# Token loads and attention steps moved in the slot tables of a hybrid decoder layer, and the last tile's final norm in halves of 512 columns

## Chip, cores and metric

One Trainium2 chip, all 8 cores, one launch. Each core handles one of eight prompt sequences and 16 of 128 single-token samples; the cores do not talk to each other. The metric is the device time in microseconds of the slowest core. TensorE is called PE, VectorE DVE, ScalarE ACT, GpSimd POOL; SP is the engine that issues most transfers.

## What is computed

One decoder layer and a final norm, for a prompt of 2048 tokens a core (x) and for the samples:

```
z  = rmsnorm(x) @ w_in                     # columns: xr | gr | q | k | v
rec = scan(conv4(xr), gates) * gelu(gr)    # RG-LRU, a linear recurrence over the tokens
att = window_attention(q, k, v, sinks)     # this block of 128 tokens and the one before
h  = x + concat(rmsnorm(rec), rmsnorm(att)) @ w_out
y  = h + (silu(hn @ w_gate) * (hn @ w_up)) @ w_down     # hn = rmsnorm(h)
out = rmsnorm(y)
```

The model width is 1024, the FFN width 2816, and there are 8 heads of 64 with 2 KV heads.

## The kernel before

**Tiles and stages.** The prompt is cut in 4 tiles of 512 tokens (u = 0 to 3), each of 4 blocks of 128 tokens (s). Stage t runs the FFN of tile t on PE, and between its pieces the front half of tile u = t + 1: norm 1, input projection, RG-LRU, attention, output projection, norm 2. A stage has 68 slots. Slot j ends with piece j of the FFN: in each half of 34, 22 gate and up pieces (8 matmuls of 128x512 each, line 637) and 12 down-projection pieces (line 666). Everything else of a slot is emitted before its FFN piece. Stage -1 has only a front half, stage 3 only an FFN.

**What sets the order.** `timetable(t)` takes the table `STARTS[t]` (the start slots of the steps, by kind, for the four blocks, or for eight pairs of block and heads, `att`), adds stage offsets, sorts by slot, and every engine walks the same list and emits its own share. Each engine then executes its instructions strictly in that order, and waits on semaphores. So one number in `STARTS` moves instructions on up to five engines.

**Weights.** FFN weights are 68 units of 256 KB. `WF` holds 9 (`NW`). In stage 0 POOL loads every unit from the f32 weights (line 1346), and SP stores the even ones as bf16 to a scratch tensor `wf_scr` (line 1390, `store(g)`, in slot g); in stage 1 POOL loads and SP stores the odd ones and SP reloads the even ones from scratch (line 1386); later all come from scratch. A buffer is loaded again only when PE is through with it, and, if it is being kept, when its store has landed. In stage 0 that makes POOL's load in slot g + 1 wait for SP's store of slot g. In stage 1 it makes SP's own load in slot g + 1 wait for SP's own store of slot g.

**Token loads.** Norm 1 of tiles 2 and 3 reads its block of tokens from one buffer, `XSTG`, 512 KB, filled by SP (line 1461, step `xstg`). SP waits there until DVE has normalized the block before (`xn`, line 996). ACT squares the block (line 796), POOL makes the power -1/2 (lines 1271 and 1274), DVE scales it, PE transposes it, ACT copies it. A token load of stage t is emitted three slots ahead of `n1` for its block. I write XSTG(2,1) for tile 2, block 1.

**Attention.** `att` step 0 is the score matmuls on PE (line 570), step 1 the masked maxima on DVE (line 1078, four of them), step 2 the exponentials on ACT (line 871). POOL adds the sink (line 1322), on which ACT's small exponential (line 877) waits. In stages 0 and 1 PE transposes and ACT copies (`PTS`, line 884); in stage 2, where u = 3, SP transposes by a DMA (line 1473). Then PE multiplies by V (line 584) and DVE divides (lines 1097 to 1106). `tail` and `wout` follow (transposes at line 593, the output projection at line 606).

**The end.** In stage 3 the last down-projection column half is done block after block (11 matmuls each, line 655). After each block DVE adds (line 1141), ACT squares 1024 columns (line 796), POOL makes the power, DVE scales (line 988) and SP stores 512 KB (line 1440). At the end SP waits for these stores.

## Time and profile before

| what | value |
|---|---|
| time, median of 3 runs | 807.18 us (807.13 to 807.26) |
| time of the profiled execution | 811.1 us |
| span of its slowest core, core 1 | 809.6 us |
| spans of all cores | 795.4 to 809.6 us |
| PE busy, DVE busy, ACT busy, POOL busy | 90%, 56%, 44%, 24% |
| mean granted clock of PE | 0.966 of full speed on core 1 |
| share of the 16 DMA engines, from page part 3 | 43.3% SP's queue, 22.9% POOL's |

The stages start on core 1 near 121 us (stage 0), 318 us (stage 1), 515 us (stage 2) and 683 us (stage 3). A busy share tells nothing of one stage; the idle time ahead of an instruction, in brackets in the rows below, does, together with the name of what released it.

### The profile page before, as it was taken

How to read it: one execution, taken by the hardware profiler on the slowest of the kernel's cores; microseconds unless marked ns; L12 is line 12 of the kernel's file. 1: busy time of each engine (PE TensorE's matmuls, PEld its weight loads, DVE VectorE, ACT ScalarE, POOL GpSimd, SP SyncE). 2: the span in 40 equal slices, each digit the busy share in tenths (PEclk: the TensorE clock that was granted, in tenths of full speed). 3: DMA queues.
4: the chain of work that ended last, by engine and by line, in shares of the span. 5: the costliest groups of instructions: out<-in, count | busy, mean ns of one | idle time of the engine just before them, and what ended most of it. 6: DMA issues, size and time to landing. Idle time of an engine off the chain costs nothing.

```text
span 809.6 us, 14869 instructions; the slowest of 8 cores (795.4 to 809.6 us)
## 1 busy us (share of the span) xinstructions
PE 728.5 (90%) x4650; PEld 359.6 (44%) x4650; DVE 456.2 (56%) x915; ACT 358.0 (44%) x654; POOL 193.2 (24%) x376
## 2 busy tenths in 40 slices
PE   1876499999999899999895999999889999999994
PEld 1432345555444455454452555544334444444441
DVE  3687853677476363566462565476756654623433
ACT  4386645574725352483643353257633332210102
POOL 3062620242363241213161122022131011100001
PEclk9997789999999999999997999999999999999998
DMA  8996240778999977399765575457656666745432
GB/s 233 303 239 144 77 119 15 125 146 138 227 161 214 195 126 185 64 243 229 178 125 143 144 187 142 142 174 241 157 157 168 132 138 167 256 137 172 148 116 104
DMA packets 74012, 131.76 MB, mean 163 GB/s; under 512 B 20320, under 2 KB 23552, under 8 KB 73776
## 3 DMA queue, kind: packets, MB, share of 16 engines
q1 hardware_dynamic: 59104, 104.99, 43.3%
q0 software_dynamic: 14832, 25.83, 22.9%
q8 instruction: 39, 0.64, 0.3%
q14 instruction: 37, 0.30, 0.1%
HBM read 127.48 MB, written 28.12 MB: 192 GB/s over the span
## 4 chain that ended last, share of the span: by engine, by line
PE 74%; DMA 7%; DVE 6%; issue 6%; ACT 3%; POOL 2%; SPq 1%; DVEq 0%; POOLq 0%; ACTq 0%
PE FB L637 33%; PE FB L666 14%; PE MB L495 7%; PE MB L606 6%; DMA wf_scr<-WF 4%; PE FB L495 2%; DMA RES<-w_in 2%; PE FB L655 1%; DMA XSTG<-xp 1%; PE MB L487 1%; DVE XC L1046 1%; PE MB L617 1%; DVE MB L1078 1%; PE FB L606 1%; PE MB L576 1%
## 5 line engine op out<-in xcount | busy, mean ns | idle before, releaser
L637 PE MATMUL FB<-XT,WF 128*128 128x512 bf16 x1408 | 323.0, 382 | 0.0
L637 PEld LDWEIGHTS FB<-XT,WF 128*128 128x128 bf16 x1408 | 134.8, 98 | 159.4 <-issue 8.2
L666 PE MATMUL FB<-WF,FFT 128*128 128x512 bf16 x660 | 151.6, 379 | 3.7 <-DVE RES L1141 3.1
L1132 DVE SCALAR_TENSOR_TENSOR TH<-TH,FB 128x512 f32<-128x512 f32 x88 | 60.3, 685 | 110.7 <-PE FB L637 105.0
L903 ACT ACTIVATE TH<-FB 128x512 f32<-128x512 f32 x88 | 52.6, 598 | 157.7 <-PE FB L637 155.4
L1346 POOL DMA_DIRECT2D WF<-w_ffn x102 | 57.6, 568 | 198.4 <-PE FB L637 72.7
L666 PEld LDWEIGHTS FB<-WF,FFT 128*128 128x128 bf16 x660 | 61.8, 98 | 75.4 <-issue 7.9
L495 PE MATMUL MB<-XT,WIN 128*128 128x512 bf16 x328 | 78.5, 385 | 0.0
L1141 DVE TENSOR_TENSOR RES<-FB,RES 128x512 f32<-128x512 f32 x64 | 42.4, 691 | 60.4 <-PE FB L666 55.4
L1271 POOL TENSOR_SCALAR SM<-SM 128x1 f32<-128x1 f32 (+1 forms) x68 | 18.1, 266 | 236.8 <-ACT JUNK L796 221.9
L1134 DVE SCALAR_TENSOR_TENSOR FFT<-FB,TH 128x512 bf16<-128x512 f32 x88 | 60.9, 692 | 9.4
L796 ACT ACTIVATE JUNK<-RES 128x1024 bf16<-128x1024 f32 x36 | 38.0, 1054 | 52.8 <-DVE RES L1141 28.1
L871 ACT ACTIVATE P<-MB,SM 128x256 bf16<-128x256 f32 x112 | 44.2, 476 | 23.1 <-DVE SM L1078 18.0
L495 PEld LDWEIGHTS MB<-XT,WIN 128*128 128x128 bf16 x328 | 31.6, 99 | 35.7 <-issue 1.6
L1078 DVE CUSTOM_DVE_ANT_0 MB<-MB,MASK,NSINK 128x256 f32<-128x256 f32 x96 | 40.9, 487 | 6.3 <-PE MB L570 6.3
L1274 POOL TENSOR_TENSOR SM<-SM,PW 128x1 f32<-128x1 f32 (+1 forms) x68 | 41.3, 607 | 10.1
L1046 DVE SCALAR_TENSOR_TENSOR XC<-XR,COLS,XC 128x512 f32<-128x512 f32 x48 | 36.1, 752 | 5.2
L804 ACT COPY XT<-MB 128x1024 bf16<-128x1024 bf16 x24 | 24.1, 1010 | 28.4 <-PE MB L487 28.4
L1123 DVE SCALAR_TENSOR_TENSOR RES<-MB,SM,RES 128x512 f32<-128x512 f32 x28 | 20.8, 750 | 25.6 <-PE MB L606 25.6
L1322 POOL TENSOR_TENSOR SM<-SM,COLS 128x4 f32<-128x4 f32 x32 | 11.2, 350 | 92.1 <-DVE SM L1078 66.0
L487 PE MATMUL MB<-IDB,XN 128*128 128x128 bf16 (+1 forms) x200 | 16.4, 231 | 16.4 <-DVE XN L996 16.4
L606 PE MATMUL MB<-WOUT,REC 128*128 128x512 bf16 x112 | 30.4, 396 | 0.5 <-ACT XT L804 0.5
(252 smaller groups left out, 861.2 us busy)
## 6 DMA issues: line engine op xcount, KB each, us to landing
WF<-wf_scr SPq DMA_DIRECT2D x162, 256.0 KB, 3.0
WF<-w_ffn POOLq DMA_DIRECT2D x94, 256.0 KB, 6.7
wf_scr<-WF SPq DMA_DIRECT2D x64, 256.0 KB, 6.6
RES<-xp SPq DMA_DIRECT2D x16, 512.0 KB, 6.8
y_p<-RES SPq DMA_DIRECT2D x16, 512.0 KB, 4.7
RES<-w_in SPq DMA_DIRECT2D x14, 512.0 KB, 7.9
XSTG<-xp SPq DMA_DIRECT2D x9, 512.0 KB, 7.9
RES<-w_out SPq DMA_DIRECT2D x8, 512.0 KB, 6.3
```

The source lines that it names most:

```text
L495: ins = e.matmul(ps[:, :], WIN[:, ch, c, :], XT1[:, c, :], start=(c == 0), stop=(c == 7))
L606: ins = e.matmul(ps[:, :], x, WOUT[:, c, dh * 512:(dh + 1) * 512], start=(c == 0), stop=(c == 7))
L637: ins = e.matmul(FB[ib][:, :], w, XT2[:, c, :], start=(c == 0), stop=(c == 7))
L666: ins = e.matmul(FB[s][:, :], FFT[:, fl * 512 + s * 128:fl * 512 + (s + 1) * 128], w, start=(fl == 0), stop=(fl == HF - 1))
L871: e.activation(P[m % 2][:, hc * 256:(hc + 1) * 256], MB.of(("sc", u, m, hc // 2))[:, (hc % 2) * 256:(hc % 2 + 1) * 256], AF.Exp, bias=SM[: ...
L903: e.activation(TH[:, f % 2, :], FB[2 * fl % 4][:, :], AF.Tanh, scale=0.5).then_inc(*done("th", t, f))
L1046: e.scalar_tensor_tensor(xc[:, :], xr[:, j:j + 512], cw(j), xc[:, :], ALU.mult, ALU.add).then_inc(*done("conv", u, c, j))
L1078: e.tensor_tensor_reduce(sc, sc, MASK[:, 0, :], scale=-1.0, scalar=NSINK[:, 4 * cp + hc:4 * cp + hc + 1], op0=ALU.add, op1=ALU.min, accum_ ...
L1132: e.scalar_tensor_tensor(TH[:, f % 2, :], TH[:, f % 2, :], 1.0, FB[(2 * fl + 1) % 4][:, :], ALU.add, ALU.mult).then_inc(*done("thu", t, f))
L1134: e.scalar_tensor_tensor(FFT[:, fl * 512:(fl + 1) * 512], FB[2 * fl % 4][:, :], 0.5, TH[:, f % 2, :], ALU.mult, ALU.mult).then_inc(*done(" ...
L1141: e.tensor_tensor(x, FB[s][:, :], x, ALU.add).then_inc(*done("add", t, h, dh, s))
L1346: e.dma_start(out=WF[:, n % NW, 0:width(n)], in_=wf_d[n % UNITS, :, 0:width(n)]).then_inc(*landed(*unit_landed(n)))
```

## The change

Five edits. (1) The token loads get start slots of their own, `xstg`, in place of "three slots ahead of n1". (2) Norm 1 of tile 2 (stage 0) moves from slots 35, 40, 46, 57 to 35, 42, 49, 57, that of tile 3 (stage 1) from 28, 38, 50, 56 to 28, 37, 47, 56. (3) In stage 2 the attention steps 1, 2 and 3 move from slots 17, 20, 27 to 15, 21, 26. (4) For the last tile's final norm, ACT squares columns 0 to 511 early, in slots 64 to 67, and columns 512 to 1023 after the last add; POOL adds the two sums; DVE scales in two instructions. (5) SP stores the first half of the columns, ACT the second.

```
-               "wout": (42, 47, 51, 62), "n2": (55, 55, 56, 63), "n1": (35, 40, 46, 57),
+               "wout": (42, 47, 51, 62), "n2": (55, 55, 56, 63), "n1": (35, 42, 49, 57), "xstg": (32, 38, 46, 53),
...
-               "n1": (28, 38, 50, 56), "xres": (12, 13, 14, 15)},
-          2: {"kv": 0, "q": 1, "rg": (4, 16), "rstat": 31, "att": (10, 17, 20, 27, 32, 37, 42, 46),
+               "n1": (28, 37, 47, 56), "xstg": (24, 31, 40, 50), "xres": (12, 13, 14, 15)},
+          2: {"kv": 0, "q": 1, "rg": (4, 16), "rstat": 31, "att": (10, 15, 21, 26, 32, 37, 42, 46),
...
+    if t == NT - 1:
+        for s in range(4):
+            task(64 + s, 1, "fhalf", s)
...
-                task(at["n1"][s] - 3 if u else XSTG_SLOT, 1, "xstg", u + 1, s)
+                task(at["xstg"][s] if u else XSTG_SLOT, 1, "xstg", u + 1, s)
...
+        def fhalf(k, s):
+            act.wait_ge(*after("add", NT - 1, 1, 0, s))
+            act.wait_ge(*latest("sq"))
+            e.activation(JUNK[:, 0:512], RES[(NT - 1) % 2][:, s, 0:512], AF.Square, accum_out=SM[:, 16 + s:17 + s]).then_inc(*done("sq", "fh", s))
...
+                if kind == "f" and u == NT - 1:
+                    e.activation(JUNK[:, 512:1024], src[:, 512:1024], AF.Square, accum_out=SM[:, 84 + s:85 + s]).then_inc(*done("sq", kind, u, s))
...
+            if k == 4 and kind == "f" and u == NT - 1:
+                act.wait_ge(*after("y", kind, u, s))
+                e.dma_start(out=yp_d[u * TT + s * 128:u * TT + (s + 1) * 128, 512:1024], in_=src[:, 512:1024]).then_inc(*landed(f"o_z{s}", u))
...
+                    e.scalar_tensor_tensor(src[:, 0:512], src[:, 0:512], SM[:, ro:ro + 1], GB[:, g, 0:512], ALU.mult, ALU.mult).then_inc(*done("y0", kind, u, s))
+                    e.scalar_tensor_tensor(src[:, 512:1024], src[:, 512:1024], SM[:, ro:ro + 1], GB[:, g, 512:1024], ALU.mult, ALU.mult).then_inc(*done("y", kind, u, s))
...
+                    e.tensor_tensor(SM[:, so:so + 1], SM[:, so:so + 1], SM[:, 84 + s:85 + s], ALU.add).then_inc(*done("fsum", s))
...
+            if k == 4 and kind == "f" and u == NT - 1:
+                sp.wait_ge(*after("y0", "f", u, s))
+                e.dma_start(out=yp_d[u * TT + s * 128:u * TT + (s + 1) * 128, 0:512], in_=RES[u % 2][:, s, 0:512]).then_inc(*landed(f"o_y{s}", u))
```

First place: SP's queue in stage 0. The rows are the stores of weight units (`wf_scr<-WF`), the token loads XSTG(2,1), (2,2) and (2,3), and the load of a residual block. Before:

```order
L1461 DMA XSTG<-xp 128x1024
L1454 DMA RES<-xp 128x1024
L1390 DMA wf_scr<-WF 128x1024 x3
L1461 DMA XSTG<-xp 128x1024
L1390 DMA wf_scr<-WF 128x1024 x5
L1461 DMA XSTG<-xp 128x1024
```

and now:

```order
L1485 DMA XSTG<-xp 128x1024
L1478 DMA RES<-xp 128x1024
L1411 DMA wf_scr<-WF 128x1024 x4
L1485 DMA XSTG<-xp 128x1024
L1411 DMA wf_scr<-WF 128x1024 x4
L1485 DMA XSTG<-xp 128x1024
```

The store of unit 44 now stands ahead of XSTG(2,2); the block whose `xn` that load waits for is normalized in slot 45 and no longer in 43. XSTG(2,3) keeps its place among the stores, but the `xn` it waits for moves from slot 49 to 52.

Second place: SP's queue in stage 1, from XSTG(3,0) to XSTG(3,1). Stores and loads of weight units alternate. Before, from XSTG(3,0) on:

```order
L1461 DMA XSTG<-xp 128x1024
L1390 DMA wf_scr<-WF 128x1024
L1386 DMA WF<-wf_scr 128x1024
L1390 DMA wf_scr<-WF 128x512
L1386 DMA WF<-wf_scr 128x1024
L1390 DMA wf_scr<-WF 128x1024
L1386 DMA WF<-wf_scr 128x1024
L1390 DMA wf_scr<-WF 128x1024
L1386 DMA WF<-wf_scr 128x1024
L1390 DMA wf_scr<-WF 128x512
L1386 DMA WF<-wf_scr 128x1024
L1461 DMA XSTG<-xp 128x1024
```

and now:

```order
L1485 DMA XSTG<-xp 128x1024
L1407 DMA WF<-wf_scr 128x1024
L1411 DMA wf_scr<-WF 128x1024
L1407 DMA WF<-wf_scr 128x1024
L1411 DMA wf_scr<-WF 128x512
L1407 DMA WF<-wf_scr 128x1024
L1411 DMA wf_scr<-WF 128x1024
L1407 DMA WF<-wf_scr 128x1024
L1485 DMA XSTG<-xp 128x1024
```

XSTG(3,1) has passed two stores and two loads of weight units.

Third place: DVE's queue in stage 2, slots 27 and 28. `RES<-FB,RES` are the adds of the FFN's first column half, `TI<-XR,HCAR,TI` is the recurrence scan, the rows at 1097 to 1106 divide the attention output of step 2, and an `ISA MB,SM` row with the row behind it is one of the four maxima of step 3. Before (of the four maxima one pair is shown):

```order
L1141 TENSOR_TENSOR RES<-FB,RES 128x512 x2
L1057 SCALAR_TENSOR_TENSOR TI<-XR,HCAR,TI 128x512
L1097 TENSOR_TENSOR SM<-MB,SM 128x4
L1099 RECIPROCAL SM<-SM 128x4
L1106 TENSOR_TENSOR O_1<-MB,SM 128x2x2x64
L1078 ISA MB,SM<-MB,MASK,NSINK 128x256
L1078 ISA SM 128x1
...
L1141 TENSOR_TENSOR RES<-FB,RES 128x512 x2
```

and now, the four maxima ahead of these rows:

```order
L1159 TENSOR_TENSOR RES<-FB,RES 128x512 x2
L1075 SCALAR_TENSOR_TENSOR TI<-XR,HCAR,TI 128x512
L1159 TENSOR_TENSOR RES<-FB,RES 128x512 x2
L1075 SCALAR_TENSOR_TENSOR TI<-XR,HCAR,TI 128x512
L1115 TENSOR_TENSOR SM<-MB,SM 128x4
```

Between the two pairs of adds only the scan is left; the division and the four maxima are out of it.

## Rows read from the trace of the kernel before

**Rows 1.** The list of cores: span and mean granted PE clock.
```profile
core 1: 809.6 us, clock 0.966
...
core 5: 803.1 us, clock 0.957
...
core 7: 805.4 us, clock 0.970
```
**Rows 2.** Timeline of PE, core 1: start us, us, instructions, idle before and releaser.
```profile
122.21 1.95 PE L509 MATMUL FB<-WIN,XT 128*128 128x128 bf16 x32
...
320.94 1.22 PE L509 MATMUL MB<-WIN,XT 128*128 128x128 bf16 x19
...
437.34 0.59 PE L593 MATMUL MB<-IDB,O 128*128 128x128 bf16 x4 [9.95 <-ACT PTS L884]
...
517.76 1.45 PE L509 MATMUL MB<-WIN,XT 128*128 128x128 bf16 x23
...
575.09 0.40 PE L570 MATMUL MB<-KT,QB 64*128 64x256 bf16 x4 [1.80 <-ACT P L871]
...
582.22 1.02 PE L666 MATMUL FB<-WF,FFT 128*128 128x512 bf16 x4 [0.58 <-DVE FFT L1134]
...
599.35 3.61 PE L666 MATMUL FB<-WF,FFT 128*128 128x512 bf16 x16 [3.09 <-DVE RES L1141]
```
**Rows 3.** Timeline of PE, core 2: the same projection (line 509) in three stages.
```profile
121.30 1.89 PE L509 MATMUL FB<-WIN,XT 128*128 128x128 bf16 x31
...
316.01 1.95 PE L509 MATMUL MB<-WIN,XT 128*128 128x128 bf16 x32
...
501.85 1.95 PE L509 MATMUL MB<-WIN,XT 128*128 128x128 bf16 x32
```
**Rows 4.** The chain that ended last, core 1, stage 1: start us, us, what.
```profile
417.13 7.79 DMA wf_scr<-WF
...
425.41 9.60 DMA XSTG<-xp
```
**Rows 5.** Timeline of SP's queue, core 1, stage 1: start us, us of issue.
```profile
410.39 0.38 SPq L1390 DMA_DIRECT2D wf_scr<-WF  x1
...
435.60 0.94 SPq L1386 DMA_DIRECT2D WF<-wf_scr  x2
```
**Rows 6.** Stretches of core 1: length, busy PE, PEld, DVE, ACT, POOL, then clock.
```profile
437.00:441.00 4.00, 3.66 (x12) 1.59 (x13) 1.21 (x2) 2.84 (x8) 0.51 (x2) 0.52 0.65 241
```
**Rows 7.** Timeline of SP's queue, core 1, stage 0.
```profile
255.13 0.33 SPq L1461 DMA_DIRECT2D XSTG<-xp  x1
255.55 11.72 SPq L1390 DMA_DIRECT2D wf_scr<-WF  x5
```
**Rows 8.** Timeline of POOL, core 1, stage 0.
```profile
265.99 0.61 POOL L1346 DMA_DIRECT2D WF<-w_ffn  x1 [6.62 <-DVE SM L1078]
```
**Rows 9.** PE's waits, core 5: who for whom, total us, times, longest.
```profile
PE MB L593 <- ACT PTS L884: 3.3, 2, 2.4
```
**Rows 10.** PE's waits, core 7.
```profile
PE MB L593 <- ACT PTS L884: 7.1, 2, 4.1
```
**Rows 11.** Timeline of DVE, core 1, stage 2.
```profile
593.92 2.06 DVE L1057 TENSOR_TENSOR_SCAN TI<-XR,HCAR,TI 128x512 f32<-128x512 f32 x1 [0.56 <-POOL TI L1297]
...
598.51 1.28 DVE L1141 TENSOR_TENSOR RES<-FB,RES 128x512 f32<-128x512 f32 x2
```
**Rows 12.** Groups of instructions, core 1, 785 us to the end: busy us, mean ns.
```profile
L988 DVE SCALAR_TENSOR_TENSOR RES<-RES,SM,GB 128x1024 f32<-128x1024 f32 x4 | 5.1, 1284 | 1.3 <-POOL SM L1274 1.1
L796 ACT ACTIVATE JUNK<-RES 128x1024 bf16<-128x1024 f32 x4 | 4.2, 1057 | 18.0 <-DVE RES L1141 18.0
...
L1271 POOL TENSOR_SCALAR SM<-SM 128x1 f32<-128x1 f32 x4 | 0.8, 190 | 106.3 <-ACT JUNK L796 106.3
```
**Rows 13.** Costliest groups of the page: the 512-column activation.
```profile
L903 ACT ACTIVATE TH<-FB 128x512 f32<-128x512 f32 x88 | 52.6, 598 | 157.7 <-PE FB L637 155.4
```
**Rows 14.** Transfers from 785 us on: KB each, median us to landing.
```profile
y_p<-RES SPq DMA_DIRECT2D x4, 512.0 KB, 2.6
WF<-wf_scr SPq DMA_DIRECT2D x1, 128.0 KB, 2.0
```

More of the change, by code:

```diff
@@ L795, in norm @@
                 act.wait_ge(*latest("sq"))
-                e.activation(JUNK[0:R, :], src, AF.Square, accum_out=SM[0:R, so:so + 1]).then_inc(*done("sq", kind, u, s))
+                if kind == "f" and u == NT - 1:
+                    e.activation(JUNK[:, 512:1024], src[:, 512:1024], AF.Square, accum_out=SM[:, 84 + s:85 + s]).then_inc(*done("sq", kind, u, s))
+                else:
+                    e.activation(JUNK[0:R, :], src, AF.Square, accum_out=SM[0:R, so:so + 1]).then_inc(*done("sq", kind, u, s))
+            if k == 4 and kind == "f" and u == NT - 1:
+                act.wait_ge(*after("y", kind, u, s))
+                e.dma_start(out=yp_d[u * TT + s * 128:u * TT + (s + 1) * 128, 512:1024], in_=src[:, 512:1024]).then_inc(*landed(f"o_z{s}", u))
             if k == 4 and kind not in ("f", "fs") and not by_dma(kind, u):
@@ L973, in act_program @@
         act.wait_ge(*after("der"))
-        walk(e, {"norm": norm, "kv": kv, "q": q, "rg": rg, "att": att, "tail": tail, "ffn": ffn, "sffn": sffn, "smp": smp})
+        walk(e, {"fhalf": fhalf, "norm": norm, "kv": kv, "q": q, "rg": rg, "att": att, "tail": tail, "ffn": ffn, "sffn": sffn, "smp": smp})
     def dve_program(e):
@@ L987, in norm @@
                 dve.wait_ge(*after("l_gb"))
+                if kind == "f" and u == NT - 1:
+                    e.scalar_tensor_tensor(src[:, 0:512], src[:, 0:512], SM[:, ro:ro + 1], GB[:, g, 0:512], ALU.mult, ALU.mult).then_inc(*done("y0", kind, u, s))
+                    e.scalar_tensor_tensor(src[:, 512:1024], src[:, 512:1024], SM[:, ro:ro + 1], GB[:, g, 512:1024], ALU.mult, ALU.mult).then_inc(*done("y", kind, u, s))
+                    return
                 e.scalar_tensor_tensor(src, src, SM[0:R, ro:ro + 1], GB[0:R, g, :], ALU.mult, ALU.mult).then_inc(*done("y", kind, u, s))
@@ L1279, in norm @@
                 pool.wait_ge(*after("sq", kind, u, s))
+                if kind == "f" and u == NT - 1:
+                    e.tensor_tensor(SM[:, so:so + 1], SM[:, so:so + 1], SM[:, 84 + s:85 + s], ALU.add).then_inc(*done("fsum", s))
+                    pool.wait_ge(*after("fsum", s))
                 power(SM[0:R, ro:ro + 1], SM[0:R, so:so + 1], 1, 1.0 / D, EPS, 0, ("rv", "rs"), kind, u, s)
@@ L1437, in norm @@
                 e.dma_start_transpose(out=dst[:, :, s * 128:(s + 1) * 128], in_=XN[XNSLOT[(kind, u, s)]][:, :]).then_inc(*landed(*turned(kind, u, s)))
-            if k == 4 and kind == "f":
+            if k == 4 and kind == "f" and u == NT - 1:
+                sp.wait_ge(*after("y0", "f", u, s))
+                e.dma_start(out=yp_d[u * TT + s * 128:u * TT + (s + 1) * 128, 0:512], in_=RES[u % 2][:, s, 0:512]).then_inc(*landed(f"o_y{s}", u))
+            elif k == 4 and kind == "f":
                 sp.wait_ge(*after("y", "f", u, s))
@@ L1498, in sp_program @@
             sp.wait_ge(*after(f"o_y{s}", NT - 1))
+            sp.wait_ge(*after(f"o_z{s}", NT - 1))
         sp.wait_ge(*after("o_ys"))
```

## The prediction

> **What bounds the kernel now.** The metric is the slowest core, so I read the list of cores first. Core 1 ends at 809.6 us, core 7 at 805.4, core 5 at 803.1 [rows 1], and the fastest, core 2, at 795.4. All run the same program with the same amount of data, so some 14 us of core 1's span are waits that core 2 does not have. The second view is PE's timeline at one landmark that every stage has, the value projection of line 509. Core 1 needs 320.94 - 122.21 = 198.7 us for stage 0 and 517.76 - 320.94 = 196.8 us for stage 1 [rows 2]; core 2 needs 316.01 - 121.30 = 194.7 and 501.85 - 316.01 = 185.8 [rows 3]. So core 1 loses 4.0 us in stage 0 and 11.0 us in stage 1. The third view is the idle time in front of PE's instructions, and the fourth the queues of SP and POOL behind it.
>
> Stage 1: PE stood 9.95 us in front of a transpose of line 593, released by ACT's copy of line 884 [rows 2]. The chain shows why ACT was late: it stood in front of the square of block 1 of tile 3, whose token load XSTG(3,1) was issued at 425.41 and took 9.60 us [rows 4]. The load itself was issued late, because SP had spent the time before in pairs of "store a weight unit, wait until it has landed, load the next unit": the last such store took 7.79 us [rows 4]. The rest of the 11.0 us is clock: in the 4 us after the wait PE was granted 0.52 of full speed, that is nearly all at the lower of its two levels, 1.2 GHz [rows 6]; it fell while PE stood still.
>
> Stage 0: SP stood at XSTG(2,2) until 255.13, waiting for `xn` of the block before, and only then issued the store of unit 44, at 255.55, behind the token load [rows 7]. POOL's next weight load waits for that store and went out at 265.99, after 6.62 us of idling [rows 8]; the small sink add on which ACT waits stands behind it. ACT's copies came late, and PE waited in front of line 593 again. Core 5 has 3.3 us of that wait and core 7 7.1 us, over both stages [rows 9, 10]. The view blames DVE for POOL's idling [rows 8]; DVE was long done, and by the code the load has one more wait, the store.
>
> Stage 2: two waits, 1.80 us in front of scores (line 570) and 3.09 us in front of down-projection matmuls that need DVE's adds [rows 2].
>
> **What the change does, part by part.**
>
> *XSTG(3,1) in slot 31 for 35.* It passes two store and load pairs. On core 1 that is from 425.41 to just ahead of the store at 410.39 [rows 4, 5], so 15 us earlier. With the same 9.60 us it lands near 420, and ACT wants it near 425 (425.41 + 9.60 - about 9.4 of waiting = 425.6; now in slot 37 for 38, so about 2 us earlier). Slack 3 us or more. The wait goes whole, with its clock: -11.0 on core 1. Core 1 loses nothing but the order of 512 KB among the same bytes: the stores behind it come later by up to 9.6 us, then win this back, since the token load no longer stands ahead of the next two stores. The loads after them were issued at 435.60 [rows 5]. I take them as unchanged, at worst 2 us later (SP now waits for `xn` at slot 31).
>
> *Norm 1 and token loads of stage 0.* The store of unit 44 goes ahead of XSTG(2,2), so POOL's load in slot 45 no longer waits 10.4 us (265.99 - 255.55) behind a token load [rows 7, 8]. The sink add and ACT's copies are then in time: -4.0 on core 1, the difference to core 2. It comes back at the next store: unit 46 stands behind XSTG(2,2), and holds POOL's load of slot 47. But the work queued there behind POOL's load is a sink add of slot 49, used by ACT in slot 52, where before it was slots 46 and 47. So I cost this at nothing; without that cover it costs the 4.0 again. The same for XSTG(2,3): it waits for an `xn` three slots later, near 281 for 271, and the stores of units 54 on wait with it.
>
> *Other moves of norm 1 in stage 1.* The squares, powers, transposes and copies of blocks 1 and 2 move by one to three slots, one ACT instruction of 1.06 us each. SP passes XSTG(3,2) and (3,3) ahead of stores and loads that wait for PE anyway. Nothing; bounds 0 to +1.
>
> *Attention in stage 2.* Steps 1 and 2 are four slots apart more clearly, and the 1.80 us wait goes. But 7 us later PE waits for DVE's product at 582.22 [rows 2]. DVE does the same work between 562 and 582 in another order: the maxima of step 1 (1.6 us) ahead of a product instead of behind it. So PE arrives earlier and waits longer: I cost it at 0, bounds -1.8 and +1. Step 3: between the adds of two pairs stand now the scan alone, which ended at 595.98, and the second pair can start there, not at 598.51 [rows 11]. That is 2.5 us. Against it the maxima stand ahead of the first pair and may push the scan by 0.5 us. PE's wait of 3.09 falls to 0.5 to 1.0: -2.3. Some cores, 5 among them, wait at that place for a DMA transpose in its stead (2.57 us); it also moves by one slot, and there I take -1.0.
>
> *The end.* Square of 512 columns: 0.60 us [rows 13] for 1.06 [rows 12], -0.46. One POOL add, 0.19 [rows 12] plus about 0.15 of gap: +0.34. DVE: two halves of about 0.69 (bounds 0.64, half of the row, and 0.75) for 1.28 [rows 12], so the second half is ready 0.1 later. The last transfer is half as long: 512 KB landed in 2.6 us and 128 KB in 2.0 [rows 14], so 256 KB in 2.2, -0.4. The first half goes out 0.7 us earlier and is out of the way. Sum -0.4; I take -0.3, as ACT's issue is not in the trace (bounds -0.8 and +0.5). The early squares sit in 14 us in which ACT is idle. The skill has a rule that speaks against halving: the Trainium skill, DMA: Bandwidth & Descriptors, "Anatomy of one DMA", gives each transfer a fixed 2.0 us and then 436 bytes a nanosecond, and "Issuing engines are not separate DMA queues" says that a second issuer shares the same engines. By its formula (measured there on GpSimd's path) 512 KB would take 3.2 and 256 KB 2.6 us, a gain of 0.6 where the rows give 0.4; both say that the fixed part stays.
>
> **The sum.** Core 1: 809.6 - 11.0 - 4.0 - 2.3 - 0.3 = 792.0. Core 7: its wait was 7.1; with the clock 2 us a stage about 11, then 805.4 - 11 - 2.3 - 0.3 = 791.8. Core 5: its 3.3 us are 2.4 in stage 0 (with clock -4.0, as on core 1) and 0.9 in stage 1: 803.1 - 4.0 - 0.9 - 1.0 - 0.3 = 796.9. What else makes core 5 long is clock (0.957 against 0.966, rows of the list), which stays. So core 5 becomes the slowest, at about 797, and the time is span plus 1.5 (811.1 - 809.6): 798.4 for a profiled execution, 12.7 less. The median before is 3.9 below the profiled time. If that is general, the result is 794.5; if it is a shorter stall of core 1 in plain runs, the gone stall takes it along and 798.4 stands. I take the second, since the 3.9 is of the size of the spread between cores, and add half a microsecond for waits that show once others are gone: **799.0**.
>
> **Rivals.**
>
> *A. The held stores show in stage 0.* Token load, store and POOL's weight load stand in slots 43, 44, 45 before; now in 46, 46, 47 and again in 53, 54, 55, after a later `xn`. If the second place costs what the first did, each core gets +4.0 back. For it: the store behind a token load took 10.4 us, and two slots are about 4 us. Against: POOL's powers for norm 2 behind it have a few slots. Core 5: 801 span, time 802 to 803.
>
> *B. Weight units late in stage 1.* The loads of 435.60 feed pieces that PE wants 5 to 7 us later once it no longer stands still until 437. At a landing of up to 7.8 us (the store's) PE waits up to 3 us and perhaps 2 of clock. Core 1: 797, time unchanged to 800. It would have to be 5 us more to matter.
>
> *C. Within 0.2%.* The plain runs' 805.7 (807.2 - 1.5) are set by something that the change leaves alone, in all runs the same core. Against: no core but 1 is above 805.4 even with the profiler. 806 to 808.
>
> *D. Slower.* Mechanism A in both new places, with SP's ring as the cause: each store waits for the whole 512 KB ahead of it, POOL stands 6 us twice. Then 4.0 go and 8.0 come, +4.0 on every core; if core 1's long wait is not in plain runs, 807.2 + 4.0 = 811. It decides when POOL is held beyond some 3 us more than its followers can bear, at both places. The Trainium skill, DMA: Bandwidth & Descriptors, "Queues, rings and completion order", says that descriptors on a ring are consumed in order, which would make the store behind the token load late at every place; that agrees with the 10.4 us of the trace.
>
> **Chances.** Forecast 0.60 (795 to 801), A 0.15, B with more than 5 us 0.05, C 0.07, D 0.10, faster than 795 0.03. Range 794.5 to 805.5. Within 0.2% (1.6 us, about what a measurement of this kernel can tell from no change) 0.07; slower 0.10; faster 0.83.
>
> **What would show it.** Right: no PE wait above 2 us at the line 593 transposes in stages 0 and 1 on any core; XSTG(3,1) issued near 410 on core 1 and no ACT wait for XSTG; stage 0 near 195 and stage 1 near 186 us on all cores; PE's wait for the adds in stage 2 under 1 us; the score wait of 1.80 gone but a wait of about 2 to 2.5 at the down-projection that follows; from the last matmul to the end 0.3 us less. Wrong: POOL idle over 6 us in slots 47 or 55 with ACT waiting for its sink add or its powers; PE waiting for `WF` near slots 44 to 46 of stage 1; a slowest core that waits in a place I have not named.

## The result and the profile after

The change makes the kernel faster: 798.47 us (median of four, 796.67 to 800.13) for 807.15; the ratio is 0.9904, 95% interval 0.9881 to 0.9926. Forecast was 799.0. The profiled execution took 800.13 us, for 811.1. In some executions the cores of one die, or of both, are granted a lower clock and take longer; all medians and ratios here leave those executions out.

The list of cores after (answers to [rows 1]):

```profile
core 1: 796.2 us, clock 0.970
...
core 3: 798.6 us, clock 0.962
...
core 5: 796.6 us, clock 0.962
```

The slowest is core 3, not core 5, and all eight lie within 6.3 us (792.3 to 798.6), for 14.2 before. PE's timeline of core 1 (answers to [rows 2]), the four landmarks:

```profile
123.99 1.95 PE L512 MATMUL FB<-WIN,XT 128*128 128x128 bf16 x32
...
320.42 1.95 PE L512 MATMUL MB<-WIN,XT 128*128 128x128 bf16 x32
...
505.40 1.95 PE L512 MATMUL MB<-WIN,XT 128*128 128x128 bf16 x32
...
774.32 5.99 PE L658 MATMUL FB<-WF,FFT 128*128 128x512 bf16 x27 [0.37 <-DVE RES L1159]
```

The same distances on all cores, worked out from these landmarks. "Stage 2 and 3" goes from the value projection of stage 2 to the first matmul of line 655 (now 658), where the last column half begins:

| | before, core 1 | before, eight cores | after, core 1 | after, eight cores |
|---|---|---|---|---|
| stage 0 | 198.7 | 194.7 to 202.7 | 196.4 | 194.8 to 198.0 |
| stage 1 | 196.8 | 185.8 to 196.8 | 185.0 | 185.0 |
| stage 2 and 3 | 270.2 | 270.2 to 272.1 | 268.9 | 268.9 to 269.5 |

**Stage 1.** SP's queue on core 1, XSTG(3,1) and its neighbours (answers to [rows 4, 5]), and then ACT's square of that block:

```profile
407.06 0.32 SPq L1407 DMA_DIRECT2D WF<-wf_scr  x1
409.45 0.33 SPq L1485 DMA_DIRECT2D XSTG<-xp  x1
409.88 0.38 SPq L1411 DMA_DIRECT2D wf_scr<-WF  x1
```
```profile
421.63 1.07 ACT L807 ACTIVATE JUNK<-XSTG 128x1024 bf16<-128x1024 f32 x1
```

It goes out at 409.45 for 425.41, and the square shows no wait in brackets. No PE wait above 0.4 us is left in stage 1 on core 1 but that of 1.56 us for the samples, which was there before.

**Stage 0.** SP's queue and POOL on core 1 (answers to [rows 7, 8]):

```profile
243.96 3.12 SPq L1411 DMA_DIRECT2D wf_scr<-WF  x4
263.07 0.33 SPq L1485 DMA_DIRECT2D XSTG<-xp  x1
263.50 3.90 SPq L1411 DMA_DIRECT2D wf_scr<-WF  x4
280.68 0.33 SPq L1485 DMA_DIRECT2D XSTG<-xp  x1
```
```profile
270.86 1.06 POOL L1367 DMA_DIRECT2D WF<-w_ffn  x2 [4.93 <-DMA wf_scr<-WF]
271.93 0.22 POOL L1343 TENSOR_TENSOR SM<-SM,COLS 128x4 f32<-128x4 f32 x1
```

The held store has moved to the next token load as foreseen, and POOL still stands 4.93 us for it here, 4.1 to 7.8 us on the eight cores. But PE shows no wait above 0.4 us behind it on any core: the work queued behind POOL's load is wanted later now. XSTG(2,3) goes out at 280.68; "near 281" was forecast. Stage 0 "near 195 on all cores" came true on four; the other four take 196.4 to 198.0 (see "What is left").

**Stage 2.** PE's timeline of core 1, its waits above 0.3 us up to the adds:

```profile
554.41 1.89 PE L498 MATMUL MB<-XT,WIN 128*128 128x512 bf16 x8 [0.60 <-ACT P L885]
...
562.08 0.38 PE L538 MATMUL MB<-XCB,BDA 128*128 128x512 bf16 x1 [0.61 <-ACT XCB L848]
...
568.08 0.38 PE L538 MATMUL MB<-XCB,BDA 128*128 128x512 bf16 x1 [0.66 <-ACT TI L858]
571.01 0.38 PE L542 MATMUL MB<-XCB,BDX 128*128 128x512 bf16 x1 [0.64 <-DVE O L1124]
...
585.48 3.61 PE L669 MATMUL FB<-WF,FFT 128*128 128x512 bf16 x16 [0.47 <-DVE RES L1159]
```

The adds cost 0.47 for 3.09. The 1.80 in front of the scores and the 0.58 behind it are gone, but four waits of 0.60 to 0.66 stand at other places.

**The end.** DVE and POOL on core 1, the last block (answers to [rows 12]):

```profile
784.15 0.69 DVE L1159 TENSOR_TENSOR RES<-FB,RES 128x512 f32<-128x512 f32 x1
...
785.31 0.75 DVE L1003 SCALAR_TENSOR_TENSOR RES<-RES,SM,GB 128x512 f32<-128x512 f32 x1 [0.47 <-POOL SM L1292]
...
785.98 0.75 DVE L1004 SCALAR_TENSOR_TENSOR RES<-RES,SM,GB 128x512 f32<-128x512 f32 x1
...
788.25 0.74 DVE L1004 SCALAR_TENSOR_TENSOR RES<-RES,SM,GB 128x512 f32<-128x512 f32 x1
```
```profile
785.86 0.25 POOL L1299 TENSOR_TENSOR SM<-SM 128x1 f32<-128x1 f32 x1 [0.65 <-ACT JUNK L805]
786.27 0.50 POOL L1289 TENSOR_SCALAR SM<-SM 128x1 f32<-128x1 f32 x1 [0.16 <-POOL SM L1299]
786.92 0.55 POOL L1292 TENSOR_TENSOR SM<-SM,PW 128x1 f32<-128x1 f32 x1
```

From the start of the last add (784.15) to the end of the last scaling (788.99) it is 4.84 us; before it was 4.42 (797.80 to 802.22). From there to the end of the span it is 7.21 for 7.38. So the halves make the tail 0.25 us longer here (0.29 on the mean of eight cores), where -0.3 was forecast, and POOL's tensor_scalar, 0.19 in [rows 12], takes 0.50.

### The profile page after: what moved, and what is told of

The parts are those of the page before. It is cut to its first block, busy times and chain, and to the rows that moved or that the text cites. A ratio compares the mean times of both kernels' runs of the same rounds, so it can differ in the third digit from the quotient of the medians.

```text
span 798.6 us, 14905 instructions; the slowest of 8 cores (792.3 to 798.6 us)
## 1 busy us (share of the span) xinstructions
PE 733.2 (92%) x4650; PEld 362.0 (45%) x4650; DVE 456.8 (57%) x919; ACT 359.4 (45%) x662; POOL 195.6 (24%) x380
## 4 chain that ended last, share of the span: by engine, by line
PE 76%; DVE 7%; issue 7%; ACT 5%; DMA 2%; POOL 2%; DVEq 0%; SPq 0%; POOLq 0%; ACTq 0%
PE FB L640 34%; PE FB L669 16%; PE MB L498 7%; PE MB L609 6%; DVE XC L1064 1%; DMA RES<-xp 1%; PE MB L490 1%; PE MB L620 1%; DMA RES<-w_in 1%; PE FB L609 1%; DVE MB L1096 1%; PE MB L579 1%; ACT P L885 1%; PE MB L573 1%; PE MB L587 1%
## 5 line engine op out<-in xcount | busy, mean ns | idle before, releaser
L807 ACT ACTIVATE JUNK<-RES 128x1024 bf16<-128x1024 f32 x32 | 33.7, 1054 | 36.8 <-DVE RES L1141 20.5
L609 PE MATMUL MB<-WOUT,ATT 128*128 128x512 bf16 x112 | 29.6, 388 | 0.0
```

What stands on the lines that cost most here:

```text
L609: ins = e.matmul(ps[:, :], x, WOUT[:, c, dh * 512:(dh + 1) * 512], start=(c == 0), stop=(c == 7))
```

## The experiments

Every ratio is to the kernel before, run on the same chip; the fourth column has the median of that kernel there, as chips differ by up to 3.4 us. Two ratios whose intervals overlap are not told apart by the time. The stage lengths are the smallest and largest of the eight cores in one profiled execution.

| kernel | median | ratio (95%) | before, same chip | stage 0 | stage 1 | stage 2 and 3 |
|---|---|---|---|---|---|---|
| after | 798.5 | 0.9904 (0.9881 to 0.9926) | 807.2 | 194.8 to 198.0 | 185.0 | 268.9 to 269.5 |
| after, stage 0 as before | 799.8 | 0.9938 (0.9905 to 0.9970) | 803.8 | 194.6 to 199.6 | 185.0 | 268.8 to 269.5 |
| after, stage 0's block 1 as before | 801.4 | 0.9936 (0.9915 to 0.9958) | 807.1 | 194.6 to 203.0 | 185.0 | 268.9 to 269.8 |
| after, stage 1 as before | 802.5 | 0.9980 (0.9950 to 1.0009) | 803.8 | 194.8 to 198.2 | 185.8 to 197.2 | 268.9 to 269.9 |
| after, stage 2 as before | 804.3 | 0.9961 (0.9947 to 0.9974) | 807.1 | 194.8 to 199.5 | 185.0 | 270.5 to 276.1 |
| before, XSTG(3,1) in slot 31 | 807.5 | 0.9991 (0.9964 to 1.0019) | 807.1 | 194.6 to 203.1 | 185.8 to 185.9 | 270.4 to 273.6 |
| after, step 3 alone moved in stage 2 | 802.5 | 0.9947 (0.9915 to 0.9979) | 807.1 | 194.8 to 198.1 | 185.0 | 268.9 to 274.7 |
| that, copies in stage 3 | 805.2 | 0.9974 (0.9954 to 0.9994) | 807.1 | 194.7 to 198.1 | 185.0 | 271.0 to 277.0 |
| that, copies in slot 4 of stage 2 | 799.7 | 0.9908 (0.9875 to 0.9941) | 807.2 | 194.8 to 197.5 | 185.0 | 268.6 to 269.1 |
| stage 2 as before, copies in stage 3 | 808.7 | 1.0023 (1.0006 to 1.0041) | 807.1 | 194.8 to 199.8 | 185.0 | 273.4 to 279.3 |
| after, tail whole | 797.9 | 0.9882 (0.9862 to 0.9902) | 807.1 | 194.7 to 199.2 | 185.0 | 268.9 to 270.4 |
| after, tail's sum folded | 798.5 | 0.9900 (0.9878 to 0.9922) | 807.1 | 194.8 to 198.8 | 185.0 | 268.9 to 269.6 |
| folded, samples' product split | 796.7 | 0.9900 (0.9860 to 0.9940) | 803.8 | 194.6 to 199.7 | 185.0 | 268.9 to 269.3 |

### The tail: whole again, and the sum folded

Whole: the edits for `fhalf`, `fsum`, `y0` and the halved squares and stores are undone. Folded: POOL prepares the first half's sum early, and its next instruction adds it in place of the constant, so that the separate add of the two sums is gone:

```
+        def fhalf(k, s):
+            pool.wait_ge(*after("sq", "fh", s))
+            e.tensor_scalar(SM[:, 16 + s:17 + s], SM[:, 16 + s:17 + s], 1.0 / D, EPS, ALU.mult, ALU.add).then_inc(*done("fe", s))
...
-                    e.tensor_tensor(SM[:, so:so + 1], SM[:, so:so + 1], SM[:, 84 + s:85 + s], ALU.add).then_inc(*done("fsum", s))
-                    pool.wait_ge(*after("fsum", s))
-                power(SM[0:R, ro:ro + 1], SM[0:R, so:so + 1], 1, 1.0 / D, EPS, 0, ("rv", "rs"), kind, u, s)
+                    pool.wait_ge(*after("fe", s))
+                power(SM[0:R, ro:ro + 1], SM[:, 84 + s:85 + s] if kind == "f" and u == NT - 1 else SM[0:R, so:so + 1], 1, 1.0 / D, SM[:, so:so + 1] if kind == "f" and u == NT - 1 else EPS, 0, ("rv", "rs"), kind, u, s)
...
```

> The kernel after, with the last tile's final norm as before: one square of 1024 columns, no added sum, one scaling, one store of 512 KB by SP. After has 4.84 us from the start of DVE's last add to the end of its last scaling on core 1 (784.15 to 788.99), before had 4.42 (797.80 to 802.22), and from there to the end of the span 7.21 for 7.38. Theory: the halves cost more on POOL (0.89 us before, 1.61 after, from the first to the last of its instructions for the last block, since one of them stands while DVE scales the block before) than they save elsewhere. Then this kernel has 4.4 and 7.4 again, and from the last matmul to the end 11.9 to 12.0 for 12.2: 0.25 to 0.4 us faster than after on every core, which a time can hardly tell (797.5 to 798.5) but the profile can. Rival: the 4.84 comes from something that the halves have no part in (the order of the stages before, other DMA traffic); then it stays at 4.8.

> The kernel after, but POOL's added sum is folded: POOL turns the first half's sum into sum / 1024 + eps early, and the instruction behind the last square multiplies by 1/1024 and adds this column in place of the constant eps. One POOL instruction (0.25 us and a gap of 0.16) leaves the path of every block. Theory (POOL stands while DVE scales the block before): the first POOL instruction of the last block still starts or ends only when DVE's second half of block 2 is done, so from the start of the last add to the end of the last scaling 4.84 falls to 4.3 to 4.5, and the length of that POOL instruction is 0.2 to 0.5. Rival (POOL's instructions are simply longer with the halves): 4.84 - 0.41 = 4.43 with a POOL instruction of 0.50 in front. If neither holds the path and POOL is free, 4.84 - 0.41 - 0.31 = 4.1. The time: 0.4 to 0.7 us under after, 797.8 to 798.1.

Measured, from the start of the last add to the end of the span, mean of eight cores: before 11.76, after 12.05, whole 11.78, folded 11.56 us. The part from the start of the last add to the end of the last scaling is 4.42, 4.84, 4.42 and 4.36. So the halves lose, the theory holds, and the folded form is 0.49 faster than after and 0.20 faster than before. The time of the kernel can't tell these apart: the three intervals overlap. DVE's second half of block 2 and POOL's instruction of block 3 in the folded kernel, core 1:

```profile
785.51 0.75 DVE L1004 SCALAR_TENSOR_TENSOR RES<-RES,SM,GB 128x512 f32<-128x512 f32 x1
```
```profile
786.04 0.35 POOL L1289 TENSOR_SCALAR SM<-SM 128x1 f32<-128x1 f32 x1 [1.33 <-ACT JUNK L805]
```

POOL's instruction starts while DVE scales and ends at 786.39 (786.04 + 0.35), 0.13 behind DVE's end (785.51 + 0.75 = 786.26). In after it is the same: 786.77 and 786.73. In the kernel with the tail whole it starts at 787.78, when DVE has been free for 0.1 us, and takes 0.19.

### Stage 2: the attention slots undone, and step 3 alone

```
-          2: {... "att": (10, 15, 21, 26, 32, 37, 42, 46),
+          2: {... "att": (10, 17, 20, 27, 32, 37, 42, 46),      # as before
+          2: {... "att": (10, 17, 20, 26, 32, 37, 42, 46),      # step 3 alone
```

> The kernel after with the attention slots of stage 2 as before (17, 20, 27). Theory: the waits of 1.80 (scores), 0.58 and 3.09 us (adds) come back in place of five of 0.47 to 0.66, and from the value projection of stage 2 to the last tile's tail it takes 270.2 us for 268.9 on cores whose clock does not fall behind the 3.09, and 271.7 to 272.1 where it does (half clock for 3.4 us, 1.7 us). So every core 1.3 or 3.0 slower, the time 1.5 to 3 above after: 800 to 801.5. Rival: the move gave nothing, the shorter waits are only split, and the 1.3 comes from the token loads of stage 1; then it takes 268.9 still.

> The kernel after with only step 3 of stage 2's attention moved (27 to 26); steps 1 and 2 at 17 and 20 as before. Theory: the two moves are independent. The wait for the adds is 0.5 (for 3.09), the waits of 1.80 in front of scores and 0.58 stay, and the four new waits of 0.60 to 0.66 of after are not there. From the value projection to the tail 270.2 - 2.6 = 267.6, that is 1.3 less than after, and the half clock behind 599 is not there: 797.0 to 797.5. Rival: the adds come late because of step 2's division and product on DVE, which the moves of steps 1 and 2 settle; then the wait for the adds is above 2 us and it takes 269.5 to 270.

Both took more time than expected (804.3 for 800 to 801.5, and 802.5 for 797.0 to 797.5). What neither expectation had was a wait for the DMA transpose of P. PE in front of line 587 in the kernel with stage 2 as before, core 2, and SP's queue there:

```profile
586.51 0.60 PE L587 MATMUL MB<-VTOK,PTS 128*128 128x65 bf16 x8 [6.24 <-DMA PTS<-P]
```
```profile
564.79 0.57 SPq L1437 DMA_DIRECT2D s_k<-ck  x1
565.41 0.59 SPq L1438 DMA_DIRECT2D s_v<-cv  x1
566.10 2.35 SPq L1407 DMA_DIRECT2D WF<-wf_scr  x3
571.03 7.21 SPq L1497 DMA_TRANSPOSE PTS<-P  x1
```

The chain of the same core has this transpose with its landing:

```profile
571.03 15.24 DMA PTS<-P
```

It landed in 15.24 us; the transpose before it took 3.1. Five of eight cores waited 3.1 to 6.2 us for it, three showed the old pattern, 3.09 in front of the adds. With step 3 alone six waited 3.1 to 5.3. What stands in SP's queue 6 us ahead of it are copies of the samples' caches (`s_k<-ck`, `s_v<-cv`), two of 1016 KB. In the kernel before they stand there too: the transpose behind them took 6.9 to 11.6 us on its eight cores, and two cores waited for it, 1.91 and 2.57 us. Why the waits are longer and more in this kernel is not shown. In the kernel after they stand farther off, 10.8 us (core 1), and no core waits:

```profile
560.90 0.56 SPq L1437 DMA_DIRECT2D s_k<-ck  x1
561.50 0.77 SPq L1438 DMA_DIRECT2D s_v<-cv  x1
562.37 4.96 SPq L1407 DMA_DIRECT2D WF<-wf_scr  x3
571.72 1.57 SPq L1497 DMA_TRANSPOSE PTS<-P  x1
```

That is a new theory: beside the adds, these copies make stage 2 costly. The adds alone cost too: the three cores of the kernel with stage 2 as before that did not wait for the transpose took 272.1 to 272.6 us for "stage 2 and 3", where after has 268.9 to 269.5. PE in front of the adds on one of them, core 0, where the 16 matmuls behind the wait take 5.30 us for the 3.61 of core 1 in after:

```profile
582.76 5.30 PE L669 MATMUL FB<-WF,FFT 128*128 128x512 bf16 x16 [3.09 <-DVE RES L1159]
```

Three kernels test the copies.

### The copies moved away

```
-    if t == 2:
-        task(20, 1, "copies")
+    if t == 3:                      # two kernels
+        task(20, 1, "copies")
+    if t == 2:                      # the third
+        task(4, 1, "copies")
```

> The kernel with only step 3 of stage 2's attention moved (att 10, 17, 20, 26), and in addition the three copies of the samples' caches (s_cc, s_k and s_v: 64 KB and twice 1016 KB, on SP's queue) issued in slot 20 of stage 3 in place of slot 20 of stage 2. Without that move this kernel took 804.0, since PE waited 3.1 to 5.3 us for the DMA transpose PTS<-P on six of eight cores. Theory: the transpose stands behind the two 1 MB copies on the same queue, issued 5 us ahead of it; with the copies gone its landing is about 3 us on every core and PE's wait for it is gone; what is left is 1.80, 0.58 and about 0.5 to 1.5 for the adds. From the value projection of stage 2 to the tail 267.6 to 268.6, time 797 to 798. Rival: the transpose is slow for itself, or for the weight loads around it; then waits of 3 us or more stay on several cores and the time stays at 802 to 804.

> The kernel after with the attention slots of stage 2 as before (17, 20, 27), which took 804.3 us and had waits of 3.1 to 6.2 us for PTS<-P on cores 1, 2, 3, 4 and 7, and in addition the copies of the samples' caches in stage 3. Theory: all eight cores show the pattern of 1.80, 0.58 and 3.09 and none waits for PTS; from the value projection of stage 2 to the tail 270.2, or 271.9 with a half clock behind the 3.09. The time is that of after plus 1.3 to 3: 799.8 to 801.5, that is 3 to 4 us less than without the move of the copies. Rival: the waits for PTS stay, 804.

With the copies in stage 3 none of 16 cores waited for PTS, and the same transpose landed in 3.0 to 3.3 us on all of them: with step 3 alone each core shows 1.47 to 1.49 for the adds, with the old slots each 3.09 or 3.10. But the times missed their expectations (805.2 for 797 to 798, 808.7 for 799.8 to 801.5), since something else now stood behind the copies. SP's transpose, then PE in stage 2 and in stage 3, core 1, step 3 alone:

```profile
569.88 1.22 SPq L1497 DMA_TRANSPOSE PTS<-P  x1
```
```profile
584.29 3.61 PE L669 MATMUL FB<-WF,FFT 128*128 128x512 bf16 x16 [1.49 <-DVE RES L1159]
```
```profile
720.84 9.53 PE L669 MATMUL FB<-WF,FFT 128*128 128x512 bf16 x33 [5.45 <-DMA WF<-wf_scr]
```

The expectations had nothing on this place, and all 16 cores waited there, 1.3 to 5.6 us. The third kernel puts the copies where, by its expectation, nothing waits behind them:

> The kernel with only step 3 of stage 2's attention moved (804.0 us, with waits of 3.1 to 5.3 us for PTS<-P on six cores), and the copies of the samples' caches in slot 4 of stage 2 for 20: no transpose of P is issued within some 20 us behind them. In slot 20 of stage 3 the copies took the waits for PTS away on all eight cores, but PE then waited 1.5 to 5.5 us for a weight unit (WF<-wf_scr) in stage 3. Theory: the waits come from whatever is queued behind these 2 MB on SP's ring; in slot 4 the weight units behind them have nine buffers of lead and slots of 2.5 us, so nothing waits: 1.80, 0.58 and 1.47 are left in stage 2, from its value projection to the tail 268.9 to 269.5 on every core, and the time is that of after, 797.5 to 799. Rival: four stores of 512 KB of the tile before and the weight loads stand right behind the copies, and PE waits for WF in slots 5 to 12 by 1 to 5 us; then 801 to 805.

Measured: no PE wait for PTS or WF above 0.4 us on any core, and 268.6 to 269.1 for the stage on all eight. The theory stands. The ratio is that of after (0.9908 and 0.9904); that of the copies in slot 20 is 0.9947, but its interval overlaps with theirs, so it is the profile that tells these apart. It is not wholly free: on three cores a transpose issued 24 us behind the copies took 10.2 to 11.3 us, where the same one took 3.1 to 5.0 in the other kernels, with one PE wait of 0.39. Steps 1 and 2 moved, as the change has it, or the copies moved: either way PE is free of the copies and the stage takes the same 269. No kernel here has the old slots with the copies in slot 4, so the price of the old slots without the copies is known only from the three cores above.

### Stage 0

```
-           0: {... "n1": (35, 42, 49, 57), "xstg": (32, 38, 46, 53),
+           0: {... "n1": (35, 40, 49, 57), "xstg": (32, 37, 43, 53),      # block 1 alone
+           0: {... "n1": (35, 40, 46, 57), "xstg": (32, 37, 43, 54),      # all as before
```

> The kernel after, but in stage 0 norm 1 of block 1 is back in slot 40 and XSTG(2,1) and XSTG(2,2) in slots 37 and 43 as before; block 2 (49) and 3 (57) stay late. So XSTG(2,2) stands ahead of the store of unit 44 again and nothing else of the old stage 0 is there for blocks 2 and 3. Theory (the store behind the token load holds POOL's weight load): POOL idles 6 us or more near 260 to 268 on most cores, PE waits 1.3 to 3 us in front of the transposes of the attention output on about half of them, and stage 0 takes 196.5 to 200 us on those for 194.8 (clock falls of the samples' part aside). Time 799.5 to 802. Rival (the waits came from the old places of norm 1's square, transposes and copies of block 2, or from the second token load): stage 0 is as in after, 798.5.

> The kernel after with stage 0's norm 1 and token loads as before (35, 40, 46, 57 and three slots ahead). Theory: the waits of before come back in stage 0 (1.2 to 4.5 us in front of the transposes of the attention output on about half of the cores), stage 0 takes up to 203 us there, and stages 1 and 2 stay at 185.0 and 269 on all cores. Time 801.5 to 803.5, about 4 above after. Rival: since the kernel with only block 1 back (a token load ahead of the store) measured 801.85 already, the rest of the old table adds a wait of its own; then above 804.

With block 1 alone as before, the waits are there again on four of eight cores (1.19 to 2.21 us). These are the four on which POOL stood 6.9 us or more; on the other four it stood 5.4 us or less. SP, POOL and PE of the slowest, core 6:

```profile
261.61 0.33 SPq L1485 DMA_DIRECT2D XSTG<-xp  x1
262.04 5.27 SPq L1411 DMA_DIRECT2D wf_scr<-WF  x4
```
```profile
272.71 0.61 POOL L1367 DMA_DIRECT2D WF<-w_ffn  x1 [7.04 <-DMA wf_scr<-WF]
```
```profile
275.44 0.38 PE L596 MATMUL MB<-IDB,O 128*128 128x128 bf16 x4 [1.73 <-ACT PTS L898]
```

Here the profile names the store itself, where [rows 8] blamed DVE. That is the mechanism as predicted. Not all of core 6's 203.0 us is its doing: the clock was low for 10.2 us behind the samples' product, as on the slowest cores of after, which accounts for 3.2 us, and for 3.4 us more behind the wait.

With the whole stage as before the expectation missed: 799.8 for 801.5 to 803.5, and in the profiled execution only two cores waited (0.91 and 2.28). Why fewer than in the kernel before is not shown. The ratios put the price of the old stage 0 at 0.3%, with intervals that overlap with that of after. On one chip the kernel with the old stage 0 took 797.9 to 803.5 us (ten runs) and the last kernel below, with the new one, a tail 0.49 us shorter and the samples' product split, 796.0 to 798.1 (six runs). That speaks for a real gain without giving its size.

### Stage 1

```
-           1: {... "n1": (28, 37, 47, 56), "xstg": (24, 31, 40, 50),
+           1: {... "n1": (28, 38, 50, 56), "xstg": (25, 35, 47, 53),      # after, stage 1 as before
...
-                task(at["n1"][s] - 3 if u else XSTG_SLOT, 1, "xstg", u + 1, s)
+                task(31 if (u, s) == (2, 1) else at["n1"][s] - 3 if u else XSTG_SLOT, 1, "xstg", u + 1, s)      # before, one number
```

> The kernel after with stage 1's norm 1 and token loads as before (28, 38, 50, 56 and three slots ahead, so XSTG(3,1) in 35). Theory: waits of 4 to 10 us at the transposes of the attention output on one or two of eight cores, stage 1 at 185.8 us on the rest, and the slowest core 5 to 11 us above the usual spread or, where the stall falls on a core that was short elsewhere, less: time 802 to 806. Rival: the stall of before needs the delays that stage 0 handed on (the store and load chain of SP starts late), which are gone; then stage 1 takes 185.8 everywhere and the time is 799.3, 0.8 above after.

> The kernel before with one edit: XSTG(3,1) in slot 31 for 35. Theory: it is this number alone that takes the long wait of stage 1 away (9.95 us on core 1, 4.08 on core 7 in the profile of before). No core waits more than 2 us at the transposes of the attention output in stage 1, and stage 1 takes 184.9 to 186.7 us on all eight cores for 182.5 to 196.8. The waits of stage 0 (1.3 to 3 us, five cores) and those of stage 2 stay. Time: the profiled cores of before without the loss of stage 1 would be at 795 to 802, so 804 to 805.5. Rival: the moves of norm 1 of blocks 1 and 2 (38 to 37 and 50 to 47) are needed too; then cores with waits above 2 us are left in stage 1 and the time stays within 0.2% of 807.6.

Undone, the long wait is back: core 3 has stage 1 at 197.2. PE and ACT of that core:

```profile
433.72 0.59 PE L596 MATMUL MB<-IDB,O 128*128 128x128 bf16 x4 [10.04 <-ACT PTS L898]
```
```profile
431.53 1.06 ACT L807 ACTIVATE JUNK<-XSTG 128x1024 bf16<-128x1024 f32 x1 [9.45 <-DMA XSTG<-xp]
```

Four others wait 1.2 to 4.4. Put into the kernel before by itself, the one number brings stage 1 to 185.8 or 185.9 on all eight cores. So it alone takes the long wait away; the 0.8 us from there to 185.0 come from the other moves of the stage. But the time doesn't move (0.9991), where 804 to 805.5 us was expected. In its profile the slowest core, 6, lost elsewhere: 203.1 us in stage 0 with a wait of 4.48. And in this profile stage 2 is dearer: four cores waited 2.8 to 4.5 us for the transpose of P, where in the kernel before two waited 1.9 to 2.6, and "stage 2 and 3" takes up to 273.6 us for 272.1.

### What is left: the clock behind the samples' product

In the profiled execution of after the cores differ mainly by stage 0 and by when it begins (121.2 to 124.8 us). Stretches of core 3, then of core 2 (length, busy PE, PEld, DVE, ACT, POOL, then clock):

```profile
197.00:200.00 3.00, 2.57 (x20) 2.60 (x20) 2.66 (x6) 2.96 (x6) 0.76 (x2) 0.86 0.55 66
200.00:203.00 3.00, 3.00 (x15) 2.98 (x15) 1.41 (x2) 0.73 (x2) 0.00 (x0) 0.50 0.36 64
203.00:206.00 3.00, 3.00 (x9) 1.12 (x10) 0.00 (x0) 0.41 (x2) 0.00 (x0) 0.50 0.28 20
206.00:209.00 3.00, 3.00 (x15) 1.62 (x14) 1.38 (x2) 1.20 (x2) 0.53 (x1) 0.50 0.93 335
```
```profile
200.00:203.00 3.00, 3.00 (x19) 1.58 (x18) 1.24 (x2) 1.09 (x2) 0.53 (x1) 0.83 0.78 266
203.00:206.00 3.00, 3.00 (x29) 1.54 (x27) 1.48 (x9) 1.92 (x4) 0.00 (x0) 1.00 1.04 393
```

Core 3 stands at the lower level, 0.50 or 1.2 GHz, past 206, core 2 is back before 203; their stage 0 takes 198.0 and 194.8. Ahead of the fall PE ran the samples' product (attention weights times values, for the single-token samples), 32 matmuls with 8 columns in f32. The last kernel cuts it in two, beside the folded sum:

```
...
+            if k in (20, 21):
+                ps = MB.of(("s_pv",))
+                for b in range(8 * (k - 20), 8 * (k - 19)):      # half of the 16 samples in each of two slots
...
```

> The kernel after with two edits. (1) The samples' product of weights and values in stage 0 (32 f32 matmuls with 8 columns as the trace counts them, and one more) is cut in two halves, in slots 21 and 22, with an FFN piece and other work between them. (2) The folded sum of the tail (measured apart: 0.48 us from the last add to the end). After has, on cores 3 and 5, a granted clock of 0.50 for 10 us behind these matmuls, on 0 and 1 for 6.8, on the others for 3.4, and stage 0 takes 198.0, 196.4 and 194.8 us; the core with the most is the slowest. Theory: the clock falls because PE does nothing but these small matmuls for 6 us, and two stretches of 3 us with FFN matmuls between them leave it high on most cores; stage 0 takes 193 to 195 us on all cores, and the time is 2.5 to 4 us below that of after and of the folded kernel (798.5): 794.5 to 796. Rival: the clock falls all the same, now perhaps twice; then stage 0 stays at 195 to 198 and the time at 798.0 to 798.5.

It is not shown to help. Stage 0 takes 194.6 to 194.8 on five cores, but 196.4, 196.5 and 199.7 on the others. Core 7 of it:

```profile
197.00:200.00 3.00, 3.00 (x9) 1.07 (x8) 1.22 (x2) 0.72 (x2) 0.00 (x0) 0.50 0.28 52
...
206.00:209.00 3.00, 3.00 (x11) 1.14 (x10) 0.00 (x0) 1.59 (x2) 0.00 (x0) 0.50 0.55 68
```

Its 796.7 us is that of a chip on which the kernel before took 803.8, and the ratio is the folded kernel's. What separates a core that falls briefly from one that falls for long stays open. No kernel here is shown faster than after by its ratio; the folded sum is so by the profile, 0.49 us of it.

## Why the prediction was right, step by step

**Right.** The time (799.0 for 798.47), its sign, and the mechanisms of stages 0 and 1, stage 1 with its size. The premise of rivals A and D was there, a held store at the second place, but POOL stood 4.1 to 7.8 us for it and its followers bore that. B did not come: no wait for WF in stage 1. C falls with the ratio.

**The sum for core 1 was 4.2 us too low** (792.0 for 796.2), in five terms: it began stage 0 1.8 us later, at 123.99 for 122.21; stage 0 took 196.4 and not 194.7, for more time at the lower clock (+1.7); stage 1 took 185.0 and not 185.8 (-0.8); stage 2 gave 1.3 and not 2.3 (+1.0); the tail +0.25 and not -0.3 (+0.55). The two largest are clock, which differs between executions of one kernel. I had taken "the gone waits" as all that sets a core apart; for the slowest of eight the rest had to be in the sum. It was in it only through core 5, whose clock I left as it was. That put the slowest core about right in size (796.9; core 5 has 796.6, core 3 798.6), not in name. Part of it is luck: on core 5 the start came 1.5 us later and the tail was 0.6 dearer than taken, while stage 0 gave 0.7, stage 1 0.2 and stage 2 1.4 more than taken, and these cancel. The half microsecond added at the end came from no row.

**"Score wait costed at 0, it rejoins at 582.22."** Wrong in its place: nothing rejoins at the down-projection. The idle time from the value projection on fell by 2.28 us (5.47 to 3.19), just what the term said, but the time by 1.3 only. Five waits stand where three were, and each stop has a price of its own: a 128x512 matmul ahead of a stop stands in the trace with 0.38 us, where in a row one takes 0.22. Stops of any length behind such a matmul are ten for six on core 7, and PE's busy time in "stage 2 and 3" (equal work) rose by 0.82 us, from 264.35 to 265.17.

**"The adds' wait to 0.5 to 1.0."** It measured 0.47, but not by step 3 alone, to which the prediction put it down: with steps 1 and 2 in their old slots it is 1.47 to 1.49.

**"Core 5, -1.0", for the transpose of P.** The step that was mis-sized most. It measured -2.4 (271.3 to 268.9). The row of 2.57 was not a small fixed delay that moves with a slot, but one draw of something that reaches 6.24. I had its queue before me and did not ask what stands ahead of it there. Undoing the slots of this one stage costs 0.57% of the time.

**The tail, "-0.3".** It measured +0.29 on the mean. ACT's square gave what was taken (0.63 for 1.06 us). The smaller transfer did too (landed in a median of 2.1 for 2.6 us), but only 0.17 us of that reached the end of the span (7.21 for 7.38), for 0.4 taken; where the rest went is not shown. POOL was mis-sized: +0.34 forecast, 1.61 - 0.89 = +0.72 measured from its first instruction's start to its last one's end, since two of its instructions ran while DVE scaled the block before. I had added durations from a profile in which the two engines did not overlap there. A rule bears on it: the Trainium skill, SBUF — State Buffer, "Who interferes with whom", says that a DVE instruction with two inputs in SBUF contends with a GpSimd instruction that reads SBUF, that the shared port pair is an exclusive lock, and that the order of issue decides who waits. The trace agrees: POOL ends 0.04 to 0.13 us behind DVE's scaling (two SBUF inputs) whenever it starts under it, and takes its usual 0.19 at 784.32, while DVE adds from PSUM (784.15 to 784.84).

**Median and profiled time.** I took 798.4 rather than 794.5, on the ground that the gap between them would go with the stall. It did for the larger part: profiled less median is 1.7 us after (800.13, 798.47) and was 3.9.

## What to carry to other kernels

With eight cores and waits that differ from core to core the time is the largest of eight draws. One edit that removes a wait on all cores may not show (0.9991), while undoing the stages singly costs 0.3% (stage 0, not clear of noise), 0.8% (stage 1) and 0.6% (stage 2), in sum 1.7%, where all together gave 1.0%: read the stages' lengths on all cores, not the time alone. Where a wait is taken out of one stage, look at the next: with XSTG(3,1) in slot 31 the kernel before showed longer waits in stage 2, though one profile of each doesn't prove the link. A short wait for a transfer in one profile is a sample, so look at what stands ahead of it in its queue and how large that is. And a chain that moves under another engine's work has to be costed with what that engine does at that moment.

## What the runs showed of the hardware

A DMA transpose issued 5.9 to 6.3 us behind two copies of 1016 KB in SP's queue, with weight loads between, landed in 6.9 to 15.2 us on all 32 cores of four kernels (before, before with XSTG(3,1) in slot 31, stage 2 as before, step 3 alone). With the copies in stage 3 the same transpose landed in 3.0 to 3.3 us on all 16 cores. What makes it 6.9 on one core and 15.2 on another, and whether its place in the queue or other traffic holds it up, is not shown.

POOL's one-column instruction takes 0.19 us alone and up to 0.50 under DVE's two-input scaling; the added sum takes 0.19 alone and up to 0.68.

After 32 small f32 matmuls PE was granted half clock, and eight FFN matmuls took 3.59 us for 1.89. By how long this lasts (3.4 to 10.3 us in the kernel after), cores that run the same program differ by 3.2 us in stage 0.
